# Token rows kept in PSUM for one pair, the last down piece in column halves, gate rows two stages earlier

### What is the reference?

```python
gates = jnp.sum(jax.nn.one_hot(idx, N_EXPERTS) * w[..., None], axis=1)      # top 2 of 16 experts per token
hid = jax.nn.silu(jnp.einsum('nd,edf->enf', n, w_gate)) * jnp.einsum('nd,edf->enf', n, w_up)
hid = hid * gates.T[:, :, None]
moe = jnp.einsum('enf,efd->nd', hid, w_down)
x = x + g * moe                                                             # g: gate row of the layer, per group of tokens
```

### What does the change do?

In the second layer the token rows x are copied by ScalarE into PSUM banks 4 to 7 before the first pair and copied back by VectorE after it, and during that pair the buffer x holds one 512 KB row block of each of two down units (load_where_parked). The first pair's transposes and down products then use banks 0, 1 and 3. The third row blocks of units 7 and 8 of the second pair are loaded right after the first pair's third gate rows are used (load_third_rows), the rest of those units in its turn (load_other_rows). In both layers the gate rows are spread in the third pair (n = 2) in place of the last one, the last down piece is loaded and multiplied in two column halves, and the first gated scatter is issued between these halves.

```diff
-LAST_PIECES = [(6, 0, 2), (6, 2, 4), (8, 0, 2), (8, 2, 4), (10, 0, 2), (10, 2, 3), (10, 3, 4)]
+AFTER_DOWN = (7, 8)
+LAST_PIECES = [(6, 0, 2, range(2)), (6, 2, 4, range(2)), (8, 0, 2, range(2)), (8, 2, 4, range(2)),
+               (10, 0, 2, range(2)), (10, 2, 3, range(2)), (10, 3, 4, range(1)), (10, 3, 4, range(1, 2))]
+GATED_ORDER = [(1, 0), (0, 0), (1, 1), (0, 1)]
+SCATTER_ORDER = {0: [(1, 0), (1, 1), (0, 0), (0, 1)], 1: GATED_ORDER}
...
+                def load_where_parked(e):
+
+                    slot = moe_slot(l, ring_turn(0, MOE_UNITS - 2 + e))
+                    src = a["w_down"][l].rearrange("e k n -> (e k n)")[e * D * D:(e + 1) * D * D].rearrange("(h p r) -> h p r", h=2, p=P)[1]
+                    sp.wait_ge(m["parked"], 2 if e else 4)
+                    sp.wait_ge(moe_ld[l][slot], 16)
+                    sp.dma_start(x[:, e, :], src[:, 2 * D:3 * D]).then_inc(moe_ld[l][slot], 16)
+
+                def load_third_rows():
+
+                    sp.wait_ge(m["rows_used"], 3)
+                    for k in AFTER_DOWN:
+                        cols = slice(2 * D, 3 * D)
+                        sp.dma_start(flat[moe_slot(l, ring_turn(1, k))][:, cols], early_src(1, k)[:, cols]).then_inc(m["half_loaded0"], 16)
+
+                def load_other_rows(k):
+
+                    o = ring_turn(1, k)
+                    slot = moe_slot(l, o)
+                    sp.wait_ge(moe_used[l], OUTSIDE + o + 1)
+                    sp.dma_start(flat[slot][:, 0:2 * D], early_src(1, k)[:, 0:2 * D]).then_inc(moe_ld[l][slot], 16)
+                    sp.dma_start(flat[slot][:, 3 * D:4 * D], early_src(1, k)[:, 3 * D:4 * D]).then_inc(m["half_loaded0"], 16)
...
                     load_quarter(1)
+                    load_where_parked(1)
+                    load_where_parked(0)
                     load_rows(0, MOE_UNITS - 2, 0)
+                    load_third_rows()
                     load_rows(1, 0, 3)
...
+                        if l == 1 and early and (n, k) == (1, 0):
+                            pe.wait_ge(m[f"yd{j}_ready"], 1)
...
+                        if (k, c1, js[-1]) == (10, 4, 0):
+                            scatter_gated(0)
...
-                        pe.wait_ge(m["y_added"], 4 * n + 4)
-                        expert_gate_rows(1)
-                        expert_gate_rows(0)
                     product(n, 0, (0, 1), hgT, m["hg_ready"])
...
                     product(n, 2, (0, 1), hgT, m["hg_ready"], m["gate_half"])
+                    if isinstance(n, int) and n == 2:
+                        pe.wait_ge(m["y_added"], 4 * n + 4)
+                        expert_gate_rows(1)
+                        expert_gate_rows(0)
...
+                def park(t, u):
+
+                    act.wait_ge(*emptied_by({(0, 0): ("hT", 1, 1, 0, 0), (0, 1): ("hT", 1, 1, 0, 1), (1, 0): ("hk", 1, 1, 1), (1, 1): ("hk", 1, 0, 0)}[t, u]))
+                    act.activation(bank[4 + 2 * t + u][:, :], x[:, t, u * UC:(u + 1) * UC], ACT.Copy).then_inc(m["parked"], 1)
...
                         gate_down(1, 0)
+                        gate_down(0, 0)
                         dve.wait_ge(moe_used[l], used(n, 11))
                         gate_down(1, 1)
+                        gate_down(0, 1)
                         return
...
+                    if first and l:
+                        dve.wait_ge(moe_used[l], used(0, 11))
+                        for t in (1, 0):
+                            for u in range(2):
+                                dve.tensor_copy(x[:, t, u * UC:(u + 1) * UC], bank[4 + 2 * t + u][:, :]).then_inc(m["y_added"], 1)
```

More of the change, by code:

```diff
@@ L393, in build @@
         moe_ld = [[sem(f"moe_loaded{l}_{i}") for i in range(SLOTS)] for l in range(LAYERS)]
-        last_ld = [[sem(f"last_loaded{l}_{i}") for i in range(len(LAST_PIECES))] for l in range(LAYERS)]
+        last_ld = [sem(f"last_loaded{i}") for i in range(len(LAST_PIECES))]
         ahead_ld = [[sem(f"ahead_loaded{l}_{e}") for e in range(2)] for l in range(LAYERS)]
@@ L427, in build @@
             "gates_spread", "gates_ready", "kept_loaded0", "kept_loaded1", "gates_picked", "gt_done", "gt_ready", "ht_done", "ht_ready", "yd0_ready", "yd1_ready", "gate_half", "up_half", "down_half", "gate_taken", "yd_gated", "kept_used", "half_gathered", "half_ready")
-            + (("rows_used", "quarters_loaded", "half_loaded0", "half_loaded1") if l == 1 else ())} for l in range(LAYERS)]
+            + (("rows_used", "quarters_loaded", "half_loaded0", "half_loaded1", "parked") if l == 1 else ())} for l in range(LAYERS)]
         def halved(l, kind, t):
@@ L603, in load_rows @@
                     last = 2 if k else 3
-                    for c in range(last + 1):
+                    for c in range(2 if k else 4):
                         for e in range(2):
@@ L613, in load_rows, with early_src @@
                             sp.dma_start(flat[slot][:, cols], src[:, cols]).then_inc(m["half_loaded%d" % n] if c < last else moe_ld[l][slot], 16)
+                def load_where_parked(e):
[15 more added lines that the diff above has]
+                    sp.dma_start(flat[slot][:, 3 * D:4 * D], early_src(1, k)[:, 3 * D:4 * D]).then_inc(m["half_loaded0"], 16)
+                def early_src(n, k):
+                    w, half = [(a["w_gate"], 0), (a["w_gate"], 1), (a["w_up"], 0), (a["w_up"], 1),
+                               (a["w_down"], 0), (a["w_down"], 1)][k // 2]
+                    at = (2 * n + k % 2) * D * D
+                    order = "(h p r) -> h p r" if k >= 8 else "(p h r) -> h p r"
+                    return w[l].rearrange("e k n -> (e k n)")[at:at + D * D].rearrange(order, h=2, p=P)[half]
                 def load_where_kept():
@@ L634, in last_units @@
                         load_in_turn(k, at[k % 2], n * MOE_UNITS + (k + 1))
-                    for i, (k, c0, c1) in enumerate(LAST_PIECES):
+                    for i, (k, c0, c1, js) in enumerate(LAST_PIECES):
                         w, order = (a["w_up"], "(p h r) -> h p r") if k < 8 else (a["w_down"], "(h p r) -> h p r")
@@ L641, in last_units @@
                                 sp.wait_ge(moe_used[l], n * MOE_UNITS + (k + e + 1))
-                            cols = slice(D * c0, D * c1)
-                            sp.dma_start(flat[slot][:, cols], src[:, cols]).then_inc(last_ld[l][i], 16)
+                            cols = slice(D * c0 + UC * js[0], D * (c1 - 1) + UC * (js[-1] + 1))
+                            sp.dma_start(flat[slot][:, cols], src[:, cols]).then_inc(last_ld[i], 16)
                 def load_first(k):
@@ L715, in experts @@
                             load(k, (2 * n + k % 2) * D * D, ahead[k % 2].rearrange("p c n -> p (c n)"), ahead_ld[l][k % 2])
+                        elif l == 1 and n == 1 and k in AFTER_DOWN:
+                            load_other_rows(k)
                         else:
@@ L758, in _ @@
             experts(1)
[L760 to L764, removed]
+            for i, (t, u) in enumerate(SCATTER_ORDER[1]):
+                cols = slice(u * UC, (u + 1) * UC)
+                sp.wait_ge(x_ready, 4 * 3 + i + 1)
+                sp.dma_start(a[("y_prompt", "y_sample")[t]][:, cols], x[:, t, cols]).then_inc(out_y, 16)
             sp.wait_ge(out_y, 64)
@@ L1134, in gather @@
                 def gather(n, halves=(0, 1)):
-                    first = isinstance(n, int) and n == 0
+                    first, parked = isinstance(n, int) and n == 0, isinstance(n, int) and (l, n) == (1, 1)
+                    apart = bank[3] if l else bank_of(("hT", l, 1, 0, 0))
                     pe.wait_ge(m["picked"], n + 1)
+                    if first and l:
+                        pe.wait_ge(*emptied_by(("count", 1)))
                     for h in halves:
@@ L1143, in gather @@
                                 at = (4 * h + c) * P
-                                to = bank_of(("hT", l, 1, 0, 0)) if first and h == 0 and c >= 2 else bank[2 if first and h else h]
+                                to = apart if first and h == 0 and c >= 2 else bank[2 if first and h or parked and not h else h]
                                 ins = pe.matmul(to[:, c * P:(c + 1) * P], htok(t)[:, at:at + P], pick[:, t, :],
@@ L1151, in scatter @@
                 def scatter(n):
+                    if isinstance(n, int) and (l, n) == (1, 1):
+                        pe.wait_ge(m["y_added"], 4)
                     for h in range(2):
@@ L1176, in weights @@
                             return last_quarter(e)[:, j * UC:(j + 1) * UC]
+                        if l == 1 and early and (n, k, c) == (0, MOE_UNITS - 2, 2):
+                            return x[:, e, j * UC:(j + 1) * UC]
                         if apart[e]:
@@ L1184, in product @@
                     if early and l == 1 and (n, k) in ((0, MOE_UNITS - 2), (1, 0)):
-                        pe.wait_ge(m["half_loaded%d" % n], 96)
+                        pe.wait_ge(m["half_loaded%d" % n], 96 if n else 128)
```

(79 more changed lines are left out.)

### What did one profiled run look like?

How to read it: one execution, slowest core, us unless ns; L and a number is a source line. 1 busy time by engine, 2 the same in 40 slices (tenths; PEclk the granted TensorE clock), 3 DMA queues, 4 the chain that set the end, 5 groups by cost and what they waited for, 6 DMA issues and landing times.

```text
span 1240.7 us, 13760 instructions
## 1 busy us (share of the span) xinstructions
PE 1170.5 (94%) x5531; PEld 514.7 (41%) x5531; DVE 279.6 (23%) x673; ACT 187.5 (15%) x441; POOL 56.4 (5%) x68
## 2 busy tenths in 40 slices
PE   4999999999998889899999999999999898898998
PEld 2445465443433333334334454743434324343432
DVE  1146533121020101021232354312021010202013
ACT  1225322000000000001022333210000100000010
POOL 0412000000000000000013100000000000000000
PEclk9999999999999999999999999999999999999999
DMA  9999999999999999999998559899999999999996
GB/s 375 389 387 369 415 424 429 423 430 428 429 424 429 430 426 429 430 427 427 421 389 268 196 214 398 359 376 407 426 426 428 427 428 428 429 428 427 430 422 282
DMA packets 60948, 494.18 MB, mean 398 GB/s; under 512 B 5586, under 2 KB 6754, under 8 KB 30052
## 3 DMA queue, kind: packets, MB, share of 16 engines
q1 hardware_dynamic: 57856, 485.88, 94.7%
q0 software_dynamic: 2864, 7.46, 1.8%
q10 hardware_dynamic: 180, 0.17, 0.0%
HBM read 490.72 MB, written 3.16 MB: 398 GB/s over the span
## 4 chain that ended last, share of the span: by engine, by line
PE 74%; DMA 20%; issue 2%; SPq 2%; DVE 1%; ACT 1%; POOL 0%; DVEq 0%; ACTq 0%
PE bank L1195 40%; PE bank L944 9%; DMA ring<-in_w_up 8%; DMA ring<-in_w_gate 5%; DMA ring<-in_w_down 3%; PE bank L1223 3%; PE bank L954 3%; PE bank L1145 3%; DMA ring<-in_w_mod 3%; PE bank L899 3%; PE bank L1156 3%; PE bank L877 2%; PE bank L961 1%; PE bank L1256 1%; PE bank L999 1%
## 5 line engine op out<-in xcount | busy, mean ns | idle before, releaser
L1195 PE MATMUL bank<-ring,hT 128*64 128x512 f32 x2520 | 576.5, 608 | 43.9 <-issue 20.3
L1195 PEld LDWEIGHTS bank<-ring,hT 128*64 128x64 f32 x2520 | 191.0, 140 | 399.8 <-issue 392.2
L944 PE MATMUL bank<-ring,hT 128*128 128x512 f32 x320 | 140.2, 595 | 2.7 <-DMA ring<-in_w_in_ab 2.4
L944 PEld LDWEIGHTS bank<-ring,hT 128*128 128x128 f32 x320 | 59.8, 190 | 78.5 <-issue 75.7
L2014 DVE TENSOR_TENSOR work<-work,bank 128x512 f32<-128x512 f32 x56 | 38.5, 688 | 163.4 <-PE bank L1156 163.2
L2007 DVE TENSOR_TENSOR work<-work,bank 128x512 f32<-128x512 f32 x32 | 22.0, 687 | 221.3 <-PE bank L1195 197.8
L1195 PE MATMUL bank<-work,hT 128*64 128x512 f32 x284 | 69.4, 593 | 0.0
L1145 PE MATMUL bank<-work 128*128 128x128 f32 x512 | 61.4, 278 | 0.3 <-DVE rc L2056 0.3
L1145 PEld LDWEIGHTS bank<-work 128*128 128x128 f32 x512 | 59.8, 195 | 2.0 <-issue 1.6
L1533 ACT ACTIVATE hT<-bank 128x512 f32<-128x512 f32 x32 | 19.0, 595 | 257.3 <-PE bank L1256 257.3
L2066 DVE COPY work<-bank 128x512 f32<-128x512 f32 x14 | 9.7, 692 | 205.5 <-PE bank L1195 205.5
(11 more groups left out here) (223 smaller groups left out, 756.9 us busy)
## 6 DMA issues: line engine op xcount, KB each, us to landing
ring<-in_w_gate SPq DMA_DIRECT2D x56, 2048.0 KB, 17.8
ring<-in_w_up SPq DMA_DIRECT2D x50, 2048.0 KB, 17.2
ring<-in_w_down SPq DMA_DIRECT2D x46, 2048.0 KB, 16.9
ring<-in_w_mod SPq DMA_DIRECT2D x23, 2048.0 KB, 10.9
work<-in_w_up SPq DMA_DIRECT2D x8, 2048.0 KB, 15.2
ring<-in_w_down SPq DMA_DIRECT2D x12, 1024.0 KB, 14.3
ring<-in_w_in_c SPq DMA_DIRECT2D x6, 2048.0 KB, 21.7
ring<-in_w_in_ab SPq DMA_DIRECT2D x4, 2048.0 KB, 21.3
```

Source lines behind the costliest of these rows:

```text
L944: ins = pe.matmul(b[:, 0:n], hT[:, c, t * P:(t + 1) * P], w[:, c, 0:n], start=i == 0, stop=i == DC - 1)
L1195: ins = pe.matmul(bank[banks[j]][64 * e:64 * e + 64, :], lhs[:, 4 * h + c, 64 * e:64 * e + 64], weights(e, c, j), start=(h, c) == (0, 0), ...
```

### How long did it take before?

| | |
|---|---|
| median of 3 runs | 1241.68 us (1240.28 to 1242.07) |
| profiled execution | 1242.56 us, span in the profile 1240.7 us |
| TensorE matmuls busy | 1170.5 us, 94% of the span |
| DMA moved | 494.18 MB, 398 GB/s over the span |
| chain that ended last | TensorE 74%, DMA 20%, issue 2%, SyncE's queue 2% |
| costliest line | L1195, the expert products: 576.5 us busy |

### What did the forecast say?

The weight stream was taken to bound later pairs, TensorE the second stage up to about 947 us. Early loads 2 + second stage's end 3 + first stage's 1 = 6 us off 1241.7: 1235.7 us, between 1231 and 1240.

### What happened to the run time?

The changed kernel takes 1246.83 us (median of 10 runs, 1244.65 to 1249.0) against 1241.7 us before on the same chip. The profiled execution took 1244.65 us, the quickest of the ten, with a span of 1242.9 us (1240.7 before), so the two traces show 2.2 us of the loss.

What follows compares the result with a forecast made beforehand.

Steps and rivals of the forecast that it cites:

- The halves at the end: Second stage's end: 2 us from half a row left, 1 us from early gating, scatter, add; first stage perhaps 1 us.
- The gate rows leave the last pair: End of each expert stage: 3.70 us of TensorE leave the last pair; most of that hits the stream instead.
- The early loads: Start of second expert stage: 2 MB fill the stream's lull, 4.9 us at most, part lost again; counted 2 us.
- The strongest way to the other side: First pairs: parking, copies back, bank waits, and third-pair gate rows cost the stream 3 to 4 us; 1245 us; slower 0.06.

### Why was the prediction wrong?

The forecast was 1235.7 us, 6 us faster, between 1231 and 1240. The kernel became 4.5 us slower, 1246.83 us (ratio 1.0036, 1.0027 to 1.0045). The main cause is the gated scatter that the change puts between the two column halves of the last down piece: with it moved behind the last half and everything else kept, the ratio falls to 1.0011 (1.0001 to 1.0021), so it costs about 3.1 us. The second is the move of the gate rows out of the last pair, 2.4 us slower by itself (ratio 1.0019).

1. **The halves at the end: forecast 2 + 1 us faster in the second stage and 1 us in the first; measured, together, 3.0 us slower (ratio 1.0024, alone on the old kernel).** The forecast had two gains here. The first, 2 us, was to come from having only half a row to multiply after the last landing (about 1231 us), while the old product ended at 1233.73. But the old product was not waiting for that landing: its 32 last products ran without a break from 1226.66 us, 7.07 us long, so that to cut the last of their pieces in two could not end them earlier. (In the changed kernel these products first wait 0.45 us, and that for an earlier piece.) With the scatters moved behind the last half, and four unread products in the last pair that kept the clock at 1.00, the last 32 products took 7.09 us and ended at 1234.02 us: this gain measured nothing. The second, 1 us for gating, scattering and adding one half early, measured 0.5 us: from the last product to the end of the span it is 6.45 us with the change, where it was 7.0. It was paid for with a delay that the forecast put at nothing. TensorE takes its work in the order in which it is written, so the second half's products were held behind a gating on VectorE (0.70 us) and the scatter (1.13 us). At the end of the first stage they began at 633.32 us, 2.0 us after the first half ended, and the next layer began at 640.16 us in place of 637.96. At the end of the kernel it was the same: first half done at 1233.43 us, second half from 1235.39, with the stream dry since about 1232. The Trainium skill, "TensorE: Matmul & The Clock Gate", section "Part 2: What happens when you issue a matmul", says it in a sentence: "The MATMULs themselves stay in program order"; the trace agrees, with those 2.0 us.

2. **The gate rows leave the last pair: forecast, most of the 3.70 us hits the stream and is lost, none of it costs; measured 2.4 us slower.** The first half of that step was right: the pieces land no earlier. What it missed is what the freed time does. TensorE now stood idle for 2.9 us before the last up units, and after it the granted clock was 0.50 (1.2 GHz) for most of the next 4 us: 32 up products took 8.78 us where they take 7.09 us at full clock, in the one pair where nothing later absorbs 1.7 us. (In earlier pairs the clock falls, too, and the stream does not slow down: between 1050 and 1100 us of the kernel before the mean is 0.93, with 427 GB/s.) With 3.70 us of products whose results nobody reads put in the old place of the gate rows, the idle time was 0.60 us, the clock stayed at 1.00 in the last pair, and the ratio went from 1.0019 to 1.0003: 2.0 us won by doing more work. The gate rows had been filling a gap. The Trainium skill, "TensorE: Matmul & The Clock Gate", section "HAM oscillation — how this bites in real kernels", describes such a fall after waits of about 3 to 5 us for a transfer; the trace agrees on the fall, with 0.50, and has it after a wait a little shorter, 2.96 us.

3. **The early loads: forecast 2 us; measured 0.4 us (ratio 0.9997, 0.9988 to 1.0007), not to be told from nothing.** The mechanism was as forecast, a lead that is partly lost again, but the size was not. Alone they put the stream 2.2 us ahead of the old kernel by 820 us; by 880 us 0.5 us were left, no more than the noise of one trace. TensorE was still the limit there (busy for all of 870 to 880 us), and the stream moved 378 GB/s in that window, where it moved 411 before; that slots came free no sooner is the likely reason and was not measured by itself.

4. **The strongest way to the other side, 1245 us, had nearly the right time for the wrong reason.** It blamed parking and a stream 3 to 4 us short. Parking costs nothing that was measured. Behind the gate rows in the third pair the stream does dip, but that (387 in place of 429 GB/s in 950 to 960 us) is worth 1.0 us, and a dip of that size is still there in the kernel with the unread products, at 1.0003.

The three parts alone give 0.0024 + 0.0019 - 0.0003 = 0.0040 over the old kernel, and all together 0.0036: they add up within the intervals. Three things stay open. The changed kernel without the scatter between the halves is still at 1.0011, and the unread products there did not lower the ratio (1.0010), though the clock stayed up: the stream, some 2 us late in that trace, was the next limit. And the traced execution of the changed kernel, 1244.65 us, is 2.2 us below the median; in it the clock fell only in the second stage's last pair, while in the run with all scatters behind the last half it fell in both, but that this makes the difference between executions was not tested. Nor was it shown why the halves alone cost 3.0 us by the ratio, when the traces show 2.1: of the time lost at the end of the first stage 0.4 us reached the last down product, and 1.7 us were lost behind it.

### What carries over to other kernels?

Work inserted in TensorE's order between two products pays twice: with its own time (here 1.13 us) and with the wait for the engine that feeds it (here 0.8 us). Put it there only if the next product's data are still certain to be in flight longer than both. Before a last transfer is cut smaller, look whether the engine waits for it at all. When work is taken out of a stretch that waits for transfers, ask what idle time it leaves and what TensorE's clock does after it; a gap in the last stage has no later stage to hide in. A lead of the stream that is won while TensorE is the limit can be gone before it counts: here 2.2 us became 0.5 us within 60 us.

### What was not expected of the hardware?

The granted clock fell to 0.50 after idle times of 2.9 us, and not each time: in the changed kernel's first stage 2.86 us of idle time were followed by 32 products in 7.09 us, and in the kernel with all scatters behind the last half 2.86 us at the same place were followed by 8.78 us. Unread products of 3.70 us in a last pair made a kernel 2.0 us faster.
